# A decoder layer on eight cores: filler matmuls of ones, no zero products in the opening, vector additions ahead of the next weights' low part, and the last down tiles in columns of 384 and 128

## What was changed

1. `WARM_ONES`: seven filler matmuls of 128x128 on a tile of ones, right after the matmuls that spread `c`, ahead of the wait for the identity. `WARM_STEPS` (at 2, 4 and 6 sums) goes from 4, 3, 1 to 6, 4, 1 matmuls.
2. The zero products in slice 0 are gone.
3. FFN1, groups 3 to 9: on ScalarE `gu_hi(g + 1, 0)` comes after `hid_hi(g, 1)`; on VectorE `gu_lo(g + 1, 0)` comes between the second and the third addition of `down(g - 1)`.
4. `down2` of chunk 4 does two of its four tiles; the other two and the two of chunk 5 are done by `one_column_part` in columns 0 to 383, then 384 to 511 (`own_cols`). The mixer's output product has the same columns, and `own_squares`, `own_h` follow them.

```diff
-SOFT = 1
 WARM = (2, 5, 6)
-WARM_STEPS = {2: 4, 4: 3, 6: 1}
+WARM_STEPS = {2: 6, 4: 4, 6: 1}
+WARM_ONES = 7
...
+        own_cols = (slice(0, 3 * P), slice(3 * P, HALF))
         row_halves = [slice(h * HALF // 2, (h + 1) * HALF // 2) for h in range(2)]
...
                     hid_hi(g, 0)
                     silu(g, 1)
+                    hid_hi(g, 1)
                     if g < GLAST:
                         gu_hi(g + 1, 0)
-                    hid_hi(g, 1)
-                    if g < GLAST:
                         gu_hi(g + 1, 1)
...
                 def own_squares(n):
-                    for h, cols in enumerate(row_halves):
+                    for h, cols in enumerate(own_cols):
...
-                    if g < GLAST:
-                        gu_lo(g + 1, 0)
                     hidden(g, 1)
                     hidden_lo(g, 1)
                     if g == GLAST:
                         dn_lo(g)
                     for m in range(DT):
+                        if g < GLAST and m == 2:
+                            gu_lo(g + 1, 0)
                         add_down(g - 1, m)
...
-                    for c, cols in enumerate(row_halves):
+                    for c, cols in enumerate(own_cols):
...
-                own_h(1, k.own_h, DN[-2][-1], DN[-1][-1], DN_BANKS)
-                for h, cols in enumerate(row_halves):
+                own_h(1, k.own_h, DN[-2][0], DN[-1][-1], DN_BANKS)
+                for h, cols in enumerate(own_cols):
...
+                for _ in range(WARM_ONES):
+                    M(bank[3][:, 0:P], k.ones[:, :].to_broadcast([P, P]), k.ones[:, :].to_broadcast([P, P]), start=True,
+                      stop=True)
                 pe.wait_ge(s_idf, 16)
...
-                                if kt < SOFT:
-                                    mm = M(gu_bank(f // 2, f % 2, part)[:, 0:2], k.zeros[:, :], x[:, 0:2], start=False,
-                                           stop=False)
...
-                def one_column_half(c, out, names, xs, first=0):
+                def one_column_part(c, out, names, xs, first=0, parts=row_halves, midway=None):
...
+                            if midway and i == 2:
+                                midway()
...
-                    one_column_half(c, bank[OUT_BANKS[c]], OUT, merged, 4)
+                    one_column_part(c, bank[OUT_BANKS[c]], OUT, merged, 4, own_cols)
...
-                def down2(c, halfway=None):
-                    n = chunk_width(c) // P
+                def down2(c):
+                    n = chunk_width(c) // P if c < CHUNKS - 2 else 2
...
-                pe.wait_ge(s_hT2_out, CHUNKS)
+                turn_hidden(CHUNKS - 1)
+                last_tiles = [k.hidT2[:, CHUNKS % 2, f] for f in (2, 3)] + [k.hidT2[:, (CHUNKS - 1) % 2, f] for f in (0, 1)]
                 for c in range(2):
-                    one_column_half(c, bank[DN_BANKS[c]], DN[-1], [k.hidT2[:, (CHUNKS - 1) % 2, f] for f in range(2)])
+                    one_column_part(c, bank[DN_BANKS[c]], [DN[-2][1], DN[-1][0]], last_tiles, 0, own_cols,
+                                    lambda: pe.wait_ge(s_hT2_out, CHUNKS))
```

12 lines of the change are left out of this document (5 added, 7 removed).

## The program it belongs to

```python
D_MODEL, SEQ, D_FF, FFN_RES = 1024, 512, 2816, 0.5

def modulate(h, g, shift, scale):
    return rms_norm(h, g) * (1.0 + scale[:, None, :]) + shift[:, None, :]

def swiglu(u, wg, wu, wd):
    return (jax.nn.silu(u @ wg) * (u @ wu)) @ wd

def reference(x, c, w_ada, b_ada, g_ffn1, w1_gate, w1_up, w1_down, g_mix, ...):
    mod = jax.nn.silu(c) @ w_ada[l] + b_ada[l]
    sh1, sc1, gt1, sh2, sc2, gt2, sh3, sc3, gt3 = jnp.split(mod, 9, axis=-1)
    u = modulate(h, g_ffn1[l], sh1, sc1)
    h = h + FFN_RES * gt1[:, None, :] * swiglu(u, w1_gate[l], w1_up[l], w1_down[l])
    u = modulate(h, g_mix[l], sh2, sc2)
    h = h + gt2[:, None, :] * hybrid_mixer(u, w_in[l], ...)
    u = modulate(h, g_ffn2[l], sh3, sc3)
    h = h + FFN_RES * gt3[:, None, :] * swiglu(u, w2_gate[l], w2_up[l], w2_down[l])
    return rms_norm(h, g_final)
```

## The kernel as it stood

| | us |
|---|---|
| median of 3 runs (lowest, highest) | 572.65 (572.26, 573.96) |
| the profiled execution's own time | 571.95 |
| span of its slowest core, core 3 | 570.1 |
| spans of all cores | 563.5 to 570.1 |
| PE busy, core 3 | 552.0 |

### Profiler output for the unedited kernel

How to read it: one execution, slowest core, us unless ns; L and a number is a source line. 1 busy time by engine, 2 the same in 40 slices (tenths; PEclk the granted TensorE clock), 3 DMA queues, 4 the chain that set the end, 5 groups by cost and what they waited for, 6 DMA issues and landing times.

```text
span 570.1 us, 7024 instructions; the slowest of 8 cores (563.5 to 570.1 us)
## 1 busy us (share of the span) xinstructions
PE 552.0 (97%) x2874; PEld 415.7 (73%) x2874; DVE 334.3 (59%) x534; ACT 181.1 (32%) x283; POOL 21.8 (4%) x31
## 2 busy tenths in 40 slices
PE   5999999999999999999899999999999999989996
PEld 3888888887888888788688888889969544543333
DVE  2798895798567576655866677486460751320003
ACT  4322631223222222312123225228532776120101
POOL 0100000000000000000000000004240000000000
PEclk9999999999999999999999999999999999999998
DMA  8999949567768869366291739534469999999992
GB/s 248 337 342 327 300 151 298 191 194 226 201 227 238 279 200 294 133 193 208 92 319 75 293 114 319 209 128 164 176 200 339 327 345 337 348 347 336 329 349 83
DMA packets 27682, 139.92 MB, mean 245 GB/s; under 512 B 3329, under 2 KB 3969, under 8 KB 17666
## 3 DMA queue, kind: packets, MB, share of 16 engines
q1 hardware_dynamic: 27216, 139.21, 74.2%
q10 hardware_dynamic: 434, 0.26, 0.3%
HBM read 139.19 MB, written 0.26 MB: 245 GB/s over the span
## 4 chain that ended last, share of the span: by engine, by line
PE 71%; issue 13%; DMA 7%; DVE 4%; ACT 4%; SPq 0%; POOLq 0%; POOL 0%; DVEq 0%; ACTq 0%
PE bank L1246 29%; PE bank L1265 15%; PE bank L1331 7%; DMA f_raw_gu<-in_gu 5%; PE bank L1373 5%; PE bank L1408 4%; PE bank L1401 3%; PE bank L1283 2%; DMA hT<-in_xT 2%; PE bank L1421 1%; ACT f_hi_gu L370 1%; PE bank L1345 1%; PE bank L1530 1%; PE bank L1297 1%; DVE minus_max L1124 1%
## 5 line engine op out<-in xcount | busy, mean ns | idle before, releaser
L1246 PE MATMUL bank<-u_hi,f_hi_gu 128*128 128x512 f32 x288 | 112.1, 389 | 0.0
L1246 PE MATMUL bank<-u_hi,f_lo_gu 128*128 128x512 f32 x288 | 112.0, 389 | 0.0
L1246 PE MATMUL bank<-u_lo,f_hi_gu 128*128 128x512 f32 x288 | 112.0, 389 | 0.0
L936 DVE SCALAR_TENSOR_TENSOR hT<-bank,gate,hT 128x512 f32<-128x512 f32 x80 | 57.3, 747 | 22.7 <-PE bank L1265 22.6
L1246 PEld LDWEIGHTS bank<-u_hi,f_hi_gu 128*128 128x128 f32 x288 | 54.1, 188 | 11.6 <-issue 0.4
L1246 PEld LDWEIGHTS bank<-u_hi,f_lo_gu 128*128 128x128 f32 x288 | 54.1, 188 | 11.2
L1246 PEld LDWEIGHTS bank<-u_lo,f_hi_gu 128*128 128x128 f32 x288 | 54.1, 188 | 11.2
L1408 PE MATMUL bank<-stream_slot,u_own 128*64 128x512 f32 (+1 forms) x288 | 61.0, 572 | 0.3 <-DVE u_own L1213 0.3
L1265 PE MATMUL bank<-f_hid_hi,f_hi_dn 128*128 128x512 f32 x144 | 56.5, 392 | 3.0 <-DVE hT L936 2.8
L1265 PE MATMUL bank<-f_hid_hi,f_lo_dn 128*128 128x512 f32 x144 | 56.1, 389 | 0.0
L1265 PE MATMUL bank<-f_hid_lo,f_hi_dn 128*128 128x512 f32 x144 | 56.0, 389 | 0.0
(11 more groups left out here) (259 smaller groups left out, 770.4 us busy)
## 6 DMA issues: line engine op xcount, KB each, us to landing
stream_slot<-in_stream SPq DMA_DIRECT2D x57, 1024.0 KB, 14.4
ada_ring<-in_w_ada SPq DMA_DIRECT2D x36, 512.0 KB, 11.9
ada_extra<-in_w_ada SPq DMA_DIRECT2D x36, 512.0 KB, 13.7
f_raw_gu<-in_gu SPq DMA_DIRECT2D x18, 1024.0 KB, 7.8
f_raw_dn<-in_dn SPq DMA_DIRECT2D x18, 512.0 KB, 6.2
f_raw_first<-in_gu_first SPq DMA_DIRECT2D x8, 512.0 KB, 16.8
hT<-in_xT SPq DMA_DIRECT2D x4, 512.0 KB, 8.7
k_w_raw<-in_wk SPq DMA_DIRECT2D x1, 1536.0 KB, 11.5
```

Of the source, the lines that this page charges most:

```text
L936: V.scalar_tensor_tensor(k.hT[:, m], bank[4 + m % 4][:, :], k.gate[:, 0, m:m + 1], k.hT[:, m], ALU.mult, ALU.add).then_inc(s_bank, 1)
L1246: mm = M(out, w, x, start=(kt == 0 and j == 0), stop=(kt == DT - 1 and j == 2))
```

## Timing with the edit

The kernel now needs 0.69% less time.

The changed kernel takes 568.47 us (median of 5 executions, 567.57 to 570.39), the kernel before 572.37 us (5, 572.15 to 573.96): ratio 0.9931, 95% interval 0.9908 to 0.9955, faster by 0.7%. A later series on another chip gave 0.9933 (0.9909 to 0.9958). These ratios count only executions in which no group of cores ran at a lowered clock for long; how often that happened is a result of its own, and the second half of this document is about it.

A forecast was written before the change was run, and what follows sets the result against it. TensorE was taken to bound the kernel, with slice 7's transfer ending the opening. Core 1's 69.8 + 305.1 + 191.9 - 0.7 = 566.1, plus 1.85 around the span, gave 567.95; a third of 0.7 made 568.2 us, range 566 to 571.

The forecast's parts named there:

- FFN1 additions ahead: FFN1 groups: additions no longer wait behind the late-weights subtraction; gains 3.8 us on core 3, 0.7 on core 1.
- Zero products: Slice 0: removal saves TensorE 2.8 us, but slice 7's transfer ends the opening, so gain 0; bounds 0 and 2.8.
- a fall of the clock for good: Rival: first slice runs dense on all cores, clock stays lower; from 0.8% less the gain is gone, 572 or more; chance 0.03.
- Waits in the opening, and the clock: Opening: TensorE waits 2.8 us more before slices 6 and 7; on core 1 4.5 us of waiting, before 1.6.
- The rival's place: Rival: waits before slices 6 and 7 drop the clock to half; 572.8 (slice 7 alone) or 576 us; chances 0.05 and 0.05.
- the prediction's own signs of being wrong: L1246 starting before 68 on core 1 or behind 72, remaining L1265 waits, or PEclk below full behind 21 us.
- Fillers: Opening: more fillers raise the clock before the sums, but slice 7's transfer hides it: 0, bounds -1.5 and +0.5.
- Columns: Last down tiles: 384/128 columns gain 0.6 us, bounds 0.2 and 0.9; mixer's output product 0.1, bounds -0.2 and 0.3.
- The two terms that were sized too high: Kernel's end: 1.2 us and 0.66 us added to 560.3, putting the end at 562.1 against 562.75.
- Spread of the cores: All cores: spans within 3 us of each other, L1246 still starting at 69 to 70 on the slow cores.
- the 69.8 of the sum: Core 1's opening in the forecast of the slowest span: 69.8 + 305.1 + 191.9 - 0.7 = 566.1 us.

The follow-up runs named there:

- third series: One chip, kernel before interleaved (median 572.81 us, 0 of 19 fallen) with four kernels: zero products in or out, slices first; tests what holds the clock.
- zeros_again: Changed kernel with the zero products of slice 0 put back: median 568.25 us, ratio 0.992 to the kernel before, 0 of 6 executions fallen.
- before_no_zeros: Kernel before with only the zero products of slice 0 taken out: median 581.55 us, 6 of 12 fallen; the others' ratio 0.9995.
- late_before: Kernel before with one added wait that delays each group's first gate and up weights from group 4 on: 591.41 us, ratio 1.033.
- late_after: Changed kernel with one added wait that delays each group's first gate and up weights from group 4 on: 601.69 us, at a low clock.
- after_again: The changed kernel itself, measured again on another chip: median 585.55 us, 6 of 10 fallen; the others' ratio to the kernel before 0.993.
- second series: One chip, kernel before (585.75 us, 11 executions) beside two late-weights kernels, slices first and zero filling; all 16 executions without zero products had lowered clocks.
- zero_fill: Changed kernel with eight products of zeros behind each of slices 5 and 6, to shorten TensorE's waits: 615.77 us, kernel before 585.75.
- first series: One chip, kernel before (633.88 us) beside new order alone, zero products back, old fillers, old columns: 631.41, 630.10, 627.48, 629.32 us; no execution kept its clock.
- slices first: Group 2's gate and up weights issued behind all eight slices; on the changed kernel with zero products back: median 567.71 us, ratio 0.990, 1 of 6 fallen.

## Review

### Why the prediction was right, and where not

The number, its sign and its main cause came out: 568.2 us forecast, 568.47 measured. Of the steps some missed. Point by point.

*FFN1 additions ahead: right, as sized.* 305.1 us was forecast on every core, 305.0 to 305.2 is there. In the third series the new order has it too (zeros_again 305.0 to 305.1), the old one has not (before_no_zeros 305.1 to 307.7). late_before, late_after and the late landings on core 5 tie it to the order; there the subtraction ended 5.9 us behind the start of the down product (238.60 - 232.73), where 5.9 was forecast. The forecast that even a landing 0.6 us into the down product does no harm was tested up to 1.9 us.

*Zero products: the cost at full clock right, the sentence on them incomplete.* They cost nothing that shows (0.9995, and zeros_again is not slower than after_again). The reason given, that an earlier issue only makes the transfer take longer, is what the eight issues and landings show. What the prediction did not see is what they were good for. It gave a fall of the clock for good a chance of 0.03, and argued from a mean clock of 0.997 and 0.999 with real products on all cores for 500 us. That argument was wrong: the kernel that gave these clocks *had* the zero products, so its rows could not tell what happens without them. In the comparison that the prediction was for, none of five executions fell; on the third chip 6 of 10 did. So the step's mechanism was the right rival with a chance far too small for chips in general. The Trainium skill, TensorE: Matmul & The Clock Gate, section "Seeing it yourself", gives 13/16 as the clock of a peak-current limit for whole dies under dense work. The level agrees (0.8125 in the records, 0.81 in the rows above), and in the second series both whole dies did fall, at 25 to 29 us. In the third series that it takes a whole die and stays while the load lasts does not agree: there it took cores 6 and 7 alone, and let them go after 160.7 us of unchanged load. That a current is behind it, no run here shows.

*Waits in the opening, and the clock: half right.* The waits ahead of slices 5 to 7 did grow: where slice 7 ends the opening they sum to 0.3 to 5.8 us, before to at most 1.5. The rival's place (slices 6 and 7) and its level were right, on three cores of eight. Its cause, the waits between slices, fits these three, but is not shown: the last section has longer waits without a fall, and zero_fill, made to test it, could not. Its price was too high: it took the whole of slice 7 at half speed, 4.6 us; the level lasted 3.4 us, cost TensorE 1.9 us (7.33 instead of 5.44) and the core 1.0. So two of the prediction's own signs of being wrong came up on core 6: PEclk below full behind 21 us, and a start of L1246 behind 72 us (72.74; without the fall of the clock 71.74, because its slice 7 landed at 61.16). The fall cost 1 us of its 568.6, which is inside the range. The Trainium skill, TensorE: Matmul & The Clock Gate, section "HAM oscillation", lets each burst behind a wait for a transfer start cold. The trace agrees for three cores and one slice; mostly it does not: core 6 did slices 5 and 6 at full clock behind waits of 1.71 and 1.53 us.

*Fillers: nothing, as forecast.* The first series shows that they do raise the clock sooner, and that slice 0 starts no sooner for it. (Behind the sums stand 5 + 6 = 11 fillers in either kernel, `WARM`, not the thirteen that the prediction counts.)

*Columns: undersized.* 0.6 + 0.1 was forecast for the end and the mixer's output product; measured are 0.83 and 0.2, together 1.0 (191.9 to 190.85), inside the bounds. VectorE's work on 384 columns began where it was put, at 560.3 us on the clock of the earlier trace rows (555.99, and all of the second FFN lies 4.32 us earlier here: 496.79 against 501.11). The two terms that were sized too high come behind it: the second part followed 1.07 us later instead of 1.2, and the last square, of 128 columns, takes 0.31 us where that of 256 took 0.42, which the sum had left out.

*Spread of the cores: wrong.* Spans within 3 us of each other were forecast; they are 562.2 to 568.6. Slice 7 lands between 55.6 and 61.2 us in one execution, before between 55.8 and 59.2, and a core that waits for it passes its landing on whole. Core 1 started the groups at 66.3 us, earlier than the 68 from which the prediction called itself wrong: because its slice landed at 55.8 (59.2 before), while the median landing of the eight cores moved by 0.6 us only. The forecast took two cores of one execution as if they were always the slow ones. The five executions' slowest spans have a median of 566.4, and 566.1 was forecast. That it is so close is in part luck: 566.4 - 305.1 - 190.85 leaves an opening of some 70.4 us for the slowest core (an estimate from these medians), 0.6 more than the 69.8 of the sum, and the end was 0.3 shorter than forecast (190.85 against 191.2); the two misses went against each other.

### What to carry to other kernels

A work item that waits for a transfer should stand, on an engine that works in order, behind the items that are ready and are waited for: moving it cost nothing and removed all of the loss, and its worth is read from the chain around one wait. Before a "useless" instruction at the start of dense work is taken out, count executions, on more than one chip, and look at the granted clock of each core, not only at a median of a few: the changed kernel gains 0.7% where the clock holds, and lost 2% in the median of a chip where it did not. The version to keep is the changed kernel with its zero products back (568.25 us, 0 of 6 fallen); slices first on top may give another 0.5 us (567.61 without its fallen execution, 1 of 6, too few to tell from 0 of 6). On a chip like those of the first two series the zero products are no cure: there the kernel before, which has them, fell in all of 11 executions and in 8 of 11.

### What the runs showed of the hardware

- TensorE's granted clock has a third level, 0.81. It came at 25 to 29 us where slice 0 was dense and at 33 to 36 us where it was thinned (first series); in the first comparison it came in none of ten executions, on the third series' chip in half of those with a dense slice 0, on the second's in all of those, on the first's in every execution of every kernel. It comes to pairs of cores at once (6 and 7 at 25.6 and 25.8 us) and need not take the others.
- At 0.81 a matmul of 512 columns follows the next in 0.262 us instead of 0.227, 15.8% more; 160 us of it cost the kernel 16 us.
- The fall to half speed in the opening is not settled by the waits alone: core 6 fell behind 1.53 and 2.60 us, but core 0 of after_again waited 2.72 and 1.26 us in the same place, and core 4 2.38 us, with the clock at full through the slices.
- It happens in the groups too: in late_before's profiled execution core 2, whose waits of L1267 reach 3.4 us, fell to half for 3.4 us at 179.3 and 216.9 us, core 3 (up to 2.6 us) at 209.4 and 247.0 us, and core 0, with 7 waits of at most 1.2 us, never there. Core 1 had one of 2.4 us and did not fall either.
- One zero product of 2 columns behind each of the 24 products of slice 0 made the difference of 1 in 31 to 12 in 22. How few would do, whether it is the thinning or the 2.8 us that it takes, why such a start keeps the clock for the 500 us behind it, and why the chips differ, is open; on the first series' chip it only put the fall off by 7 us.
